# Staggered orders for both branches of layer 0, and later places for the head stages of layer C

**Profile.** How to read it: one execution, slowest core, us unless ns; L and a number is a source line. 1 busy time by engine, 2 the same in 40 slices (tenths; PEclk the granted TensorE clock), 3 DMA queues, 4 the chain that set the end, 5 groups by cost and what they waited for, 6 DMA issues and landing times.

```text
span 2972.4 us, 31953 instructions; the slowest of 8 cores (2956.2 to 2972.4 us)
## 1 busy us (share of the span) xinstructions
PE 1822.9 (61%) x10598; PEld 970.2 (33%) x10598; DVE 1398.6 (47%) x2199; ACT 1200.8 (40%) x1828; POOL 231.5 (8%) x159
## 2 busy tenths in 40 slices
PE   3557646521566666776647456665647776787586
PEld 2223323311234334334333322233223344444333
DVE  1443454656444555555553332336353455555534
ACT  2574444410043444434432257444443355545422
POOL 1000000000002222121220000000000000000000
PEclk9778768555687887887868778785867788899786
DMA  8013203044443434253332401220204233253202
GB/s 135 3 27 50 36 1 43 1 99 127 100 57 71 85 78 93 65 79 78 86 78 44 133 10 29 43 43 1 43 0 63 37 38 42 36 64 43 36 15 82
DMA packets 194181, 162.93 MB, mean 55 GB/s; under 512 B 6963, under 2 KB 176191, under 8 KB 193702
## 3 DMA queue, kind: packets, MB, share of 16 engines
q0 software_dynamic: 118608, 84.45, 21.3%
q1 hardware_dynamic: 75414, 76.44, 8.7%
HBM read 209.84 MB, written 35.80 MB: 83 GB/s over the span
## 4 chain that ended last, share of the span: by engine, by line
PE 44%; DVE 19%; ACT 16%; issue 14%; DMA 6%; DVEq 1%; SPq 0%; ACTq 0%; POOL 0%; POOLq 0%
PE pb L525 17%; PE pb L858 4%; PE pb L956 4%; PE pb L808 4%; DVE c_U L1808 3%; DMA s_S<-sbs 2%; PE pb L716 2%; PE pb L660 2%; PE pb L598 1%; DVE c_kt L1782 1%; DVE xnT L1491 1%; DMA bss<-s_S 1%; ACT xnT L1259 1%; ACT sq L1061 1%; PE pb L876 1%
## 5 line engine op out<-in xcount | busy, mean ns | idle before, releaser
L525 PE MATMUL pb<-xnT,wb 128*128 128x512 bf16 (+1 forms) x3040 | 625.9, 362 | 49.1 <-DVE xnT L1491 24.3
L525 PEld LDWEIGHTS pb<-xnT,wb 128*128 128x128 bf16 x3040 | 268.3, 103 | 372.8 <-issue 142.6
L858 PE MATMUL pb<-wb,xnT 128*128 128x256 bf16 x1024 | 140.6, 305 | 66.6 <-DVE hs_ktm L1772 37.1
L876 PE MATMUL pb<-identB,c_kt 128*128 128x128 bf16 x256 | 30.9, 297 | 208.7 <-DVE c_kt L1782 208.7
L808 PE MATMUL pb<-xnT,wb 128*128 128x512 bf16 (+1 forms) x640 | 144.0, 362 | 19.0 <-ACT xnT L1259 19.0
L956 PE MATMUL pb<-mixT,wb 128*128 128x512 bf16 x512 | 127.6, 412 | 30.2 <-DVE mixT L1833 20.7
L858 PEld LDWEIGHTS pb<-wb,xnT 128*128 128x128 bf16 x1024 | 110.5, 109 | 97.7 <-issue 71.1
L525 PE MATMUL pb<-mixT,wb 128*128 128x512 bf16 (+1 forms) x640 | 123.5, 354 | 29.6 <-DVE mixT L1542 27.2
L1751 DVE TENSOR_SCALAR c_sg<-c_sg,dv 128x1040 f32<-128x1040 f32 (+1 forms) x32 | 26.2, 817 | 182.0 <-ACT c_g L1307 182.0
L1522 DVE TENSOR_TENSOR gi<-gi,rr 128x1040 f32<-128x1040 f32 (+1 forms) x16 | 19.7, 1233 | 174.5 <-ACT rr L1123 174.5
L1955 POOL DMA_DIRECT2D wb<-c_w_in x64 | 56.9, 892 | 547.7 <-PE pb L525 328.1
(11 more groups left out here) (313 smaller groups left out, 3752.9 us busy)
## 6 DMA issues: line engine op xcount, KB each, us to landing
wb<-c_w_in POOLq DMA_DIRECT2D x64, 512.0 KB, 7.7
wb<-ab_w_in POOLq DMA_DIRECT2D x22, 1024.0 KB, 10.6
cs<-hs_S SPq DMA_DIRECT2D x16, 1024.0 KB, 5.6
xin<-xp SPq DMA_DIRECT2D x4, 2048.0 KB, 12.0
wb<-ab_w_out POOLq DMA_DIRECT2D x8, 1024.0 KB, 9.5
bss<-s_S SPq DMA_DIRECT2D x8, 1024.0 KB, 5.3
wb<-ple_gate POOLq DMA_DIRECT2D x8, 1024.0 KB, 8.5
wb<-c_w_out POOLq DMA_DIRECT2D x8, 1024.0 KB, 8.4
```

Of the source, the lines that this page charges most:

```text
L525: i = T.matmul(pb[:, 0:tn], lhsT=w[:, kc, fcol:fcol + 128], rhs=src[:, kc, t0:t0 + tn], start=kc == 0, stop=kc == kcs - 1)
L858: i = T.matmul(pb[:, j * 256:(j + 1) * 256], lhsT=xnT[:, kc, t0:t0 + 128], rhs=wv[:, kc, :], start=kc == 0, stop=kc == 7)
L876: i = T.transpose(pv[:, j * 128:(j + 1) * 128], c_kt[s][:, j * 128:(j + 1) * 128], identB[:])
```

**Timings so far.**

| what | value |
|---|---|
| time, median of 3 runs | 2964.27 us (2963.32 to 2964.44) |
| profiled execution, its own time | 2973.41 us |
| its span, slowest core (all cores) | 2972.4 us (2956.2 to 2972.4) |
| TensorE matmul busy | 1822.9 us, 61% |
| TensorE weight loads busy (beside the matmuls) | 970.2 us, 33% |
| VectorE busy | 1398.6 us, 47% |
| ScalarE busy | 1200.8 us, 40% |
| GpSimd busy | 231.5 us, 8% |
| granted TensorE clock, mean by core | 0.775 to 0.783 |

**Reference program.**

```python
# layer 0 ("ab")
u = rmsnorm(h, norm_w) @ w_in                      # 1024 -> 4624
a_x, a_gate, b_z, b_xbc, b_dt = split(u)
# branch A: conv4, block-diagonal gates, linear recurrence
xc = causal_conv(a_x, a_conv_w, a_conv_b)
r, gi = sigmoid(xc @ w_r + b_r), sigmoid(xc @ w_i + b_i)
log_a = -8 * r * softplus(-lam)
hh = scan(exp(log_a), sqrt(-expm1(2 * log_a)) * (gi * xc))
a_out = hh * silu(a_gate)
# branch B: conv4 + silu on x, B, C; SSD in chunks of 128; gated group norm
x, B, C = split(silu(causal_conv(b_xbc, b_conv_w, b_conv_b)))
y = ssd_scan(x, softplus(b_dt + b_dt_bias), -exp(b_a_log), B, C) + b_d * x
y = y * silu(b_z)
b_out = y * rsqrt(mean_per_group(y * y) + EPS) * b_norm_w
h = h + concat(a_out, b_out) @ w_out               # 2048 -> 1024
h = h + sigmoid(h @ ple_gate) * (p @ ple_proj)
# layer 1 ("c"): rmsnorm, one projection, 16 heads of HGRN2 with a 128x128 state, head norm * gate,
# output projection, residual, gated per-layer embedding; then the final rmsnorm
```

**Modification.** Branch A follows a list of places too (`BLOCK_A`, `a_order`): a block's stages lie over 2.6 blocks, and neighbouring blocks alternate. Its pieces are 1024 wide over two banks of PSUM instead of 512. The sigmoids become tanh at half scale, the square of the decay is a multiply on VectorE instead of a second exponential on ScalarE, and the cast of the convolved block to bf16 goes from ScalarE to VectorE. The scan writes in place.
Branch B of both groups is one list (`CHUNK_B`, `b_order`): 12 convolution blocks, 16 chunks, the 8 projections of the gate, and the 8 blocks of the output projection's first half have places in it. `b_d * x` is a matmul with diagonal matrices instead of a multiply on VectorE, the sum of squares is an output of the Square, `b_norm_w` is applied with the norm, and the four evictions of a transposed chunk are one.
The state of a chunk is updated before its output is read out, `mixT` has 12 slots instead of 10, and the weight ring 8 pieces instead of 9. In layer C only the places change.

```diff
-    GROUPS = {"P": (0, 2), "A": (4,), "O": (6,)}
+    GROUPS = {"P": (0, 2), "A": (4,), "O": (6,), "Q": (0, 2, 4, 6)}
+    SINGLES = {"one": (0, 1, 2, 3, 4, 5, 6, 7), "S": (4, 5, 6, 7)}
...
         out += [("a_x", 0, ps), ("a_g", 0, ps), ("a_x", 1, ps), ("a_g", 1, ps)]
-        out += [("ab_out", 0, ps), ("ab_out", 1, ps)]
-        for g in range(2):
-            out += [("b_x", g, ps), ("b_bc", g, ps), ("b_z", g, ps)]
+        out += [("b_x", 0, ps), ("b_bc", 0, ps), ("b_x", 1, ps), ("b_z", 0, ps), ("b_bc", 1, ps), ("ab_out", 0, ps), ("ab_out", 1, ps), ("b_z", 1, ps)]
...
-HEAD = {"g": 0.0, "f": 0.16, "fs": 0.32, "ln": 0.34, "q": 0.36, "hk": 0.42, "exp": 0.60, "hl": 0.62, "A": 0.82, "hkv": 0.90, "hc": 0.98,
-        "kv": 1.08, "S": 1.10, "ho": 1.22, "o": 1.30, "hn": 1.42, "fin": 1.52}
+HEAD = {"g": 0.0, "f": 0.22, "ln": 0.40, "q": 0.42, "fs": 0.34, "hk": 0.60, "hl": 0.62, "exp": 0.75, "hkv": 1.05, "A": 1.16, "hc": 1.20,
+        "kv": 1.36, "S": 1.38, "ho": 1.50, "o": 1.74, "hn": 1.95, "fin": 2.05}
...
-        out += [(2 * p - 0.48, "v0", p), (2 * p + 0.50, "v1", p)]
+        out += [(2 * p - 0.42, "v0", p), (2 * p + 0.58, "v1", p)]
     for half in range(2):
-        out += [(8 * half + 8.70 + 0.25 * c, "op", 8 * half + c) for c in range(8)]
+        out += [(8 * half + 9.10 + 0.25 * c, "op", 8 * half + c) for c in range(8)]
     return [(st, i) for _, st, i in sorted(out)]
 
 
-RING = 9
+RING = 8
...
+BLOCK_A = {"dg": -0.50, "x": 0.0, "cv": 0.60, "ri": 1.30, "ag": 1.34, "aa": 1.70, "sq": 1.90, "mix": 2.10}
+
+
+def a_order():
+    return [(st, c) for _, st, c in sorted((c + at, st, c) for c in range(8) for st, at in BLOCK_A.items())]
+
+
+
+CHUNK_B = {"xt": -6.0, "rm": -5.9, "dec": -5.5, "xd": -3.0, "seg": -2.0, "w": 0.0, "S": 1.0, "yd": 2.0, "yo": 2.5, "s2": 3.0, "y1": 4.0, "yz": 5.0,
+           "sq": 5.5, "yn": 9.0, "yt": 10.5}
+
+
+def b_order(ps):
+
+
+    out = [(-1.0, "dt", 0)]
+    for k in range(12):
+        at = 5.5 * k if k < 6 else 40.0 + 9.0 * (k - 6)
+        out += [(at - 1.0, "bdg", k), (at, "bx", k), (at + 7.0, "bcv", k)]
+        if ps == 0:
+            out.append((at + 7.5, "bs", k))
+    for m in range(16):
+        out += [(44.0 + 9.0 * m + at, st, m) for st, at in CHUNK_B.items()]
+        if m % 2 == 0:
+            out.append((44.0 + 9.0 * m - 3.2, "z", m))
+    out += [(58.0 + 8.0 * c, "op", c) for c in range(8)]
+    return [(st, i) for _, st, i in sorted(out)]
...
-            return h % 10
-
-        def conv_stages(ps):
-            return 3 if ps == 0 else 2
+
+            return h % 12
+
+        def b_slot(c):
+
+            return (8 + c) % 12
...
-                for c, st in paired(8, 8):
+                for st, c in a_order():
                     s = c % 2
-                    if st == 0:
-                        pe.wait_ge(*weight_here(("a_x", c // 4, ps)))
-                        for ti, (t0, tn) in enumerate(tls):
-                            pb = bank.take("ax", ps, c, ti)
-                            pe.wait_ge(*bank.emptied())
-                            pe.wait_ge(*d_xn.at(ps, 0, 7))
-                            proj(pb, weight(("a_x", c // 4, ps)), (c % 4) * 128, xnT, t0, tn).then_inc(*p_ax.up(ps, c, ti))
+                    if st in ("x", "ag"):
+                        name, sig = ("a_x", p_ax) if st == "x" else ("a_g", p_ag)
+                        key = (name, c // 4, ps)
+                        pe.wait_ge(*weight_here(key))
+                        pb = bank.take_pair("Q", name, ps, c)
+                        pe.wait_ge(*bank.emptied(0))
+                        pe.wait_ge(*bank.emptied(1))
+                        pe.wait_ge(*d_xn.at(ps, 0, 7))
+                        proj(pb, weight(key), (c % 4) * 128, xnT, 0, 512)
+                        proj(pb[:, 512:1024], weight(key), (c % 4) * 128, xnT, 512, 512).then_inc(*sig.up(ps, c))
+                        if ps == 0:
+                            pb = bank.take_pair("Q", name + "s", c)
+                            pe.wait_ge(*bank.emptied(0))
+                            pe.wait_ge(*bank.emptied(1))
+                            proj(pb, weight(key), (c % 4) * 128, xnT, TH, NS).then_inc(*sig.up("s", c))
                         if c % 4 == 3:
...
+                    elif st == "cv":
+                        pb = bank.take_pair("Q", "cv", ps, c)
+                        pe.wait_ge(*bank.emptied(0))
+                        pe.wait_ge(*bank.emptied(1))
                         pe.wait_ge(*d_dg.at(ps, c))
                         pe.wait_ge(*a_ax.at(ps, c, "end"))
-                        for ti, (t0, tn) in enumerate(tls[0:2]):
-                            pb = bank.take("cv", ps, c, ti)
-                            pe.wait_ge(*bank.emptied())
+                        for t0 in (0, 512):
                             for kk in range(4):
-                                i = T.matmul(pb[:, 0:tn], lhsT=dgA[s][:, kk, :], rhs=ax[s][:, t0 + kk:t0 + kk + tn], start=kk == 0, stop=kk == 3)
-                            i.then_inc(*p_cv.up(ps, c, ti))
...
+            def out_block(ps, name, half, c, slots):
+
+                key = (name, 2 * half + c // 4, ps)
+                pe.wait_ge(*weight_here(key))
+                w = weight(key)
+                pb = bank.take_pair("P", name, ps, half, c)
+                pe.wait_ge(*bank.emptied(0))
+                pe.wait_ge(*bank.emptied(1))
+                for t0 in (0, 512):
+                    for k in range(8):
+                        i = T.matmul(pb[:, t0:t0 + 512], lhsT=w[:, k, (c % 4) * 128:(c % 4) * 128 + 128], rhs=mixT[:, slots[k], t0:t0 + 512],
+                                     start=k == 0, stop=k == 7)
+                i.then_inc(*p_out.up(name, ps, half, c))
...
+                    if st == "op":
+                        pe.wait_ge(*d_mix.at(ps, 7))
+                        out_block(ps, "ab_out", 0, m, range(8))
+                        continue
...
-                            pe.wait_ge(*d_xdt.at(ps, g, j, 1))
-                            T.matmul(pb[:, :], lhsT=identB[:], rhs=xD[s][:], start=True, stop=False)
-                            pe.wait_ge(*d_W.at(ps, g, j))
-                            for h in range(8):
-                                i = T.matmul(pb[:, h * 64:(h + 1) * 64], lhsT=Wt[s][:, h, :], rhs=xdt[s][:, h * 64:(h + 1) * 64], start=False, stop=h == 7)
-                            i.then_inc(*p_yd.up(ps, g, j))
...
+                    elif st == "yd":
+                        pb = bank.take("yd", ps, m, group="S")
+                        pe.wait_ge(*bank.emptied())
+                        pe.wait_ge(*d_con.at("dI", ps))
+                        pe.wait_ge(*d_W.at(ps, m))
+                        for h in range(8):
+                            hc = slice(h * 64, (h + 1) * 64)
+                            T.matmul(pb[:, hc], lhsT=dI[:, 8 * g + h, :], rhs=xtm[s][:, hc], start=True, stop=False)
+                            i = T.matmul(pb[:, hc], lhsT=Ee[s][:, h, :], rhs=xdt[s][:, hc], start=False, stop=True)
+                        i.then_inc(*p_yd.up(ps, m))
...
-                        A.copy(out=xcb[s][:, 0:n], in_=xc[s][:, 0:n]).then_inc(*a_xcb.up(ps, c))
...
+                            A.activation(out=dst[s][:, 0:TH], in_=pb, func=AF.Tanh, bias=vcol(bias, c), scale=0.5).then_inc(*a_ri.up(ps, c, name))
...
-                        act.wait_ge(*a_aa.at(ps, c))
-                        A.activation(out=rr[s][:, 0:n], in_=rr[s][:, 0:n], func=AF.Exp, scale=dv[:, 8 + c:9 + c]).then_inc(*a_e2.up(ps, c))
-                    elif st == 5:
-                        act.wait_ge(*a_e2.at(ps, c))
-                        A.activation(out=rr[s][:, 0:n], in_=rr[s][:, 0:n], func=AF.Sqrt, scale=-1.0, bias=1.0).then_inc(*a_sqrt.up(ps, c))
...
+                        V.tensor_copy(out=xcb[s][:, 0:n], in_=xc[s][:, 0:n]).then_inc(*d_xcb.up(ps, c))
...
+                        V.tensor_tensor(out=rr[s][:, 0:n], in0=aa[s][:, 0:n], in1=aa[s][:, 0:n], op=ALU.mult).then_inc(*d_aa.up(ps, c))
...
+                        A.activation(out=ytmp[s][:], in_=yy[s][:], func=AF.Square, accum_out=ssq[s][:, 0:1]).then_inc(*a_sqz.up(ps, m))
...
+                        A.copy(out=mixT[:, b_slot(4 * g):b_slot(4 * g) + 4, j * 128:(j + 1) * 128], in_=pb.bitcast(BF16)[:, 0:512].rearrange("p (c t) -> p c t", t=128)).then_inc(
+                            *a_yt.up(ps, m))
```

More of the change, by code:

```diff
@@ L87 @@
 class Banks:
-    GROUPS = {"P": (0, 2), "A": (4,), "O": (6,)}
+    GROUPS = {"P": (0, 2), "A": (4,), "O": (6,), "Q": (0, 2, 4, 6)}
+    SINGLES = {"one": (0, 1, 2, 3, 4, 5, 6, 7), "S": (4, 5, 6, 7)}
     def __init__(self, pairs, marks, counts):
         self.pairs, self.marks, self.counts = pairs, marks, counts
-        self.n = {name: 0 for name in ("one", *self.GROUPS)}
+        self.n = {name: 0 for name in (*self.SINGLES, *self.GROUPS)}
         self.held = [None] * 8
@@ L99, in space, with take @@
```

(151 more changed lines are left out.)

716 lines of the change are left out of this document (346 added, 370 removed).

**Forecast.** The prediction took no engine as full: the lists make engines wait for each other. From 2964 us it took 240 for layer 0 and 165 for layer C, giving 2559, say 2560 us, with a range of 2420 to 2720.

**Outcome.** Run time went down by 10.7%.

The changed kernel takes 2647.91 us (median of 4 runs, 2647.16 to 2648.22), against 2963.81 us for the kernel before in the same comparison: a ratio of 0.893, with a 95% interval from 0.892 to 0.895. It is 316 us faster. In some executions of these kernels the cores of one die show a lower granted clock and the time is some per cent longer; all times given here are of the other executions.

A forecast was written before the change was run, and what follows sets the result against it.

The forecast's parts named there:

- layer 0: Both halves' branch A, output projection and branch B: about 120 us gained per half, 2 x 120 = 240 us.
- the order of the lists: Whole kernel: no engine is full around the change; the lists make engines wait for each other.
- Layer C's term: Layer C: 85 us gained in the first half and 80 in the second, 165 us, from TensorE's waits.
- the transposes of the keys, standing a third of a head (9 us) later: Layer C: keys' transposes and scores a third of a head later cover most of a mean wait of 5.7 us.
- ScalarE stays the limit: Branch A: about 100 us of ScalarE work, 140 us with waits and run-in; 25 us gained per half.
- The term that was mis-sized: Output projection and branch B merged: 356 us to an expected 260, about 95 us gained per half.
- the estimate from loads: Merged branch B: TensorE 218 us, VectorE about 155; with convolutions' run-in and stalls at banks, 260 us.
- Merging the output projection: Second half: output projection's 37.8 us merged with branch B's 318.0, giving TensorE 36.8 + 181.6 = 218 us of work.
- The way to the other side: Ill-fitting places, blocked banks, late weights: layer 0 loses 20 us per half, layer C gains nothing; about 3005 us; slower 0.06.
- Late weights from the smaller ring: Part of the slower case, about 3005 us: the smaller weight ring brings late weights; no size of its own.

**Why the prediction held in its range and was off in its terms.**

The forecast was 2560 us, of which 240 us were to come from layer 0 and 165 us from layer C; 2647.9 us were measured, 316 us less than before. Layer C gave 165 to 168 us, so the 88 us that are missing are layer 0's: it gave about 151 us.

**The main cause** is the order of the lists, as forecast: engines that stood waiting for each other now have another block's work in between. With layer C's old places alone put back, the kernel took 2815.5 us, 168 us more, and the transposes of the keys again waited 208 us for the keys. With layer 0 alone in the old kind of order (its weights too), its wider and fewer pieces of work kept, it took 2757.0 us, 109 us more. What is left, 316 - 168 - 109 = 39 us, falls to these pieces if the parts simply add; layer C's part was seen to add to the rest of the change, the pieces were not tried alone.

**Layer C's term was right in its sum, in part by luck**: 165 us forecast, 168 measured. 85 us were expected in the first half and 80 in the second; in the traces its stretches got shorter by 119 and 46, two errors of 34 us that cancel. The step was that the transposes of the keys, standing a third of a head (9 us) later, would find the keys ready. The keys' own stage also moved later, by 0.15 of a head, so the room grew by 0.19 of a head, some 5 us; it was enough, and in the second half TensorE's wait for the keys fell from 85.9 to 2.0 us. But the transposes then found their pair of PSUM banks still held by the output of the head before, for 53.5 us. Given another pair they let the second half gain 31 us more, while the first half lost 17 us to another holder of that pair. A wait of 86 us was thus partly turned into one for room, which the forecast did not look for.

**Branch A** was forecast at 140 us in the second half, and took 135. The step behind it, that ScalarE stays the limit at about 100 us of work, is half right: its work fell to 90 us, but with the blocks in pairs again and that same work the branch took 151 us. The lighter pieces made one half of its gain of 31 us and the staggered order the other.

**The term that was mis-sized is branch B with the output projection**: 260 us forecast, 296 measured in the second half, 60 us gained instead of 95. The step that failed is the estimate from loads, "218 us of TensorE work and 155 of VectorE, with run-in and stalls 260". The loads were near enough (199 and 147 us busy), but the time from one chunk to the next was set by a loop of waits: VectorE's product with the decay matrix, TensorE, VectorE again, ScalarE's sum of squares, and then on TensorE and ScalarE whatever else stood ahead of the next chunk's exponential. There stood, for every second chunk, the gate's projection (6.1 us) and its Silu with two table loads (3.6 us), and that chunk came 16.5 us behind the one before instead of 9.2. With the exponential moved ahead of the sum of squares, the projection and the Silu, and nothing else changed, branch B took 248.7 us and the kernel 2555.6: the 36 us by which the forecast missed that stretch, and 11 more. In the two chunks compared, 5.1 of the 5.7 us gained were in the step with the gate's projection.

**Merging the output projection was counted as a gain, and was none.** With the projection ahead of branch B again the kernel took 2652 to 2654 us, hardly more than the 2647.9 us. Eight chunks took 153 us with its blocks among them and 126 us without, and by themselves, dense, the blocks' additions come every 3.5 us, 28 us for eight. TensorE was not full there: it was busy 110 of the 153 us. What grew was VectorE's time: it has the addition of a block at the same place in its list at which TensorE has the block's matmuls, and waited there for 44.9 us in all before it could go on with the chunks. With the exponential early this wait was still 40.1 us. A later place for the addition was not tried, nor the projection ahead and the exponential early together.

The way to the other side, engines standing in lists that don't fit, did happen in part: that is the mis-sized term. It cost 46 us per half of the possible gain (92 us in all, given back by that one place), not the gain itself. Late weights from the smaller ring did not come: the changed kernel's trace shows no wait of TensorE for a weight transfer.

**What to carry to other kernels.**

When several engines walk one list of stages, a sum of loads is only a bound: look for the loop of waits from one block to the next, and for what stands in any engine's list between two steps of it. Work that was put there to fill a gap lengthened this loop; put the step of the loop first and the filler behind it. Look at the filler's own end too: an engine that collects its result at the same place in the list stands there until it is made. When a wait for data goes away, look at once who holds the buffer that the freed instruction writes to.

**What the runs showed of the hardware that was not expected.**

VectorE's multiply of the queries (`c_q`, two bf16 operands and a bf16 result, 128 x 1024) is the same instruction in both halves, 16 times each. In the changed kernel, by line, first half and then second:

```profile
L1847 DVE SCALAR_TENSOR_TENSOR c_q<-c_q,c_B 128x1024 bf16<-128x1024 bf16 x16 | 78.3, 4891 | 37.1 <-ACT c_B L1376 37.1
...
L1847 DVE SCALAR_TENSOR_TENSOR c_q<-c_q,c_B 128x1024 bf16<-128x1024 bf16 x16 | 19.6, 1226 | 23.8 <-ACT c_B L1376 23.8
```

In the first half GpSimd multiplies the samples' states at the same time. One head on the timeline:

```profile
1034.63 3.60 POOL L2022 TENSOR_TENSOR hs_lm<-hs_ktm,hs_oh 16x2048 bf16<-16x2048 bf16 x1 [24.52 <-DVE hs_ktm L1842]
1037.33 5.55 DVE L1847 SCALAR_TENSOR_TENSOR c_q<-c_q,c_B 128x1024 bf16<-128x1024 bf16 x1 [2.90 <-ACT c_B L1376]
1038.19 3.60 POOL L2026 TENSOR_TENSOR hs_S<-hs_S,hs_eg 128x2048 f32<-128x2048 f32 x1
```

The multiply ends 1.09 us behind GpSimd's second operation (1042.88 against 1041.79; the profile's spans of GpSimd are rough), as if it had got nowhere until GpSimd was through. The Trainium skill, on the page "GPSIMD Engine Reference", section "Specifications", says that GpSimd shares its interfaces to SBUF with VectorE and that they contend where VectorE's instruction has two inputs there; this trace agrees, with 4.9 us on average against 1.2. It is no cost of the change: in the kernel before the same multiply and a product of only 16 columns (`mixT`) took 42.6 + 40.7 = 83.3 us in the first half's layer C, now they take 78.3 + 2.8 = 81.1. What the 60 us or so beyond the plain durations cost the kernel was not tried.

The other number is TensorE's: in the changed kernel the gate's projection of 16 matmuls took 6.1 us at 1906 us, behind the last of the output projection's blocks, and 3.6 us at 1767 and 1848 us, where these blocks stand around it. In the stretch from 1868.0 to 1987.8 us the granted clock was 0.64 on average. The 6.1 us began behind 14.4 us in which TensorE was busy for 8.2, and the projection's weight loads came every 0.43 us, which for matmuls of 512 columns is the lower of the two clocks (1.2 GHz). So time that TensorE stood idle in this loop was paid for a second time, by 2.5 us in the projection that ran next.
